# Attention with two units normalised and split together on 128 partitions

## The chip, the cores and the metric

The kernel runs on one core of one Trainium2 chip. The metric is the device time of that core in microseconds (us). The core has five engines with instruction streams of their own, ordered by semaphores: TensorE (PE, matmuls, with its weight loads listed as PEld), VectorE (DVE), ScalarE (ACT), GpSimd (POOL) and SyncE (SP, which here only issues transfers).

## The reference

The reference is one inference step of a two-layer trunk for 128 context tokens and 512 latent tokens with 1024 channels. Layer 0 has a convolution beside attention and a dense SwiGLU; layer 1 has windowed attention with a sink logit beside pooling, and a top-2-of-8 expert SwiGLU. Both attentions have 8 query heads and 2 key/value heads of 64 channels. What the change touches is the end of this function and its consumer:

```python
def attn_probs(s, sink):
    if sink is None:
        return jax.nn.softmax(s, axis=-1)
    sk = sink.astype(jnp.float32).reshape((1, N_KV_HEADS, GQA_GROUP) + (1,) * (s.ndim - 3))
    m = jnp.maximum(jnp.max(s, axis=-1, keepdims=True), sk)
    e = jnp.exp(s - m)
    return e / (jnp.sum(e, axis=-1, keepdims=True) + jnp.exp(sk - m))
...
p = attn_probs(jnp.concatenate([s_ctx, s_loc], axis=-1), sink).astype(v.dtype)
out = (jnp.einsum('bkgnql,bkld->bkgnqd', p[..., :n_ctx], v_ctx)
       + jnp.einsum('bkgnqw,bknwd->bkgnqd', p[..., n_ctx:], vw))
```

In layer 0 a latent query sees 256 cached and 512 latent keys, in layer 1 the cached ones and those within 128 tokens. Context queries see the 128 context keys only. The merged heads go, with the other mixer's channels, into one output projection.

## The kernel before

Activations lie with channels on partitions and tokens along the free axis. The projections' matmuls run on pairs of numbers: each fp32 operand is split into a rounded part ("hi") and the rest ("lo"), and three products of 128 x 128 weights are summed.

Attention works in ten **units** a layer. Units 0 to 7 are the latent tokens of one head each (512 columns), units 8 and 9 the context tokens of four heads each (4 x 128 columns). Unit u belongs to key/value head u % 2, and so to the partitions 0 to 63 or 64 to 127 (`unit_rows`, L415). For each unit:

- ACT copies the query into `qA` (L1300), DVE takes the rest into `qB` (L1712). PE multiplies queries and keys once for the row maxima (`max_scores`, L859), DVE reduces them (L1720), PE turns them into a row (`turn_max`, L877) and ACT writes that row into `qB` (L1305). All of this is done for the unit that comes next, between the key steps of the unit at work.
- For each tile of 128 keys PE makes the scores in one of two halves of `pm` (L890, L893, masks in L895), ACT takes the exponential (L1322), and PE multiplies with the values into the bank `po` (L910). The value tile has 64 columns of values and 64 columns of ones, so that half of `po`'s partitions hold the numerators and the other half the denominators, each repeated 64 times. In layer 1 a product with one row first adds the sink's share (L907); ACT has written that row into `tmpA` (L1312).
- After a unit's last key step ACT copies `po`, 128 x 512, to half of `tmpB` (L1336) and so frees `po` for the next unit's first value product. DVE takes the reciprocal of the denominators, 64 x 512, into the numerators' rows of `spread` (L1739) and multiplies (L1741). POOL splits the quotient into `mix_hi` (L593) and `mix_lo` (L595), from which the output projection reads.

ACT's order at the turn from unit u to u + 1 is: last exponential of u, `max_row` of u + 1, copy of `po`, first exponential of u + 1, query copies of u + 2. DVE runs `out(u)` after `prepare(u + 2)`, so a unit is normalised while the next one is computed; after the last `prepare` three units' `out` are left in a row. PE starts the output projection with channel tiles 4 to 7, which come from the other mixer, and waits for all units (`attended`, L937) before tiles 0 to 3.

PE, ACT and POOL run units 0 to 5 in a loop of three iterations with two units each (`units`, L440) and the rest as straight code; DVE has a loop over `out` of units 0 to 3 with the `prepare` beside it (L1751). Inside the loops, addresses and semaphore values are computed in registers.

Of the kernel before, what the change touches and what calls it, by code (L numbers as in the profile page):

```python
# [14 lines left out]
F32 = mybir.dt.float32  # L15
# [3 lines left out]
ALU = mybir.AluOpType  # L19
# [36 lines left out]
KEY_TILES = KEYS // P  # L56
UNITS = 10
CTX_UNITS = 8
STEPS = 8 * 6 + 2


# [84 lines left out]
def build(nc, xT_d, kept_d, mixer_d, route_d, iota_d, slots0_d, cond_d, condT_d, wsh_d, wmod_d, ws_d, y_d, newk_d, newv_d, rows_d, slots_d, gates_d):  # L146
    with ExitStack() as ctx:
# [276 lines left out]
                return q[rows, :, LAT:TOK]  # L424
            return q[rows, bass.ds(i + u // 2, 1), 0:LAT].rearrange("p a (b n) -> p (a b) n", b=4)

        def unit_mix(buf, u, i):
            rows, _ = unit_rows(u)
            if u >= CTX_UNITS:
                return buf[rows, 0:4, LAT:TOK]  # L430
            return buf[rows, bass.ds(i + u // 2, 1), 0:LAT].rearrange("p a (b n) -> p (a b) n", b=4)

        def blocks(a):
            return a.rearrange("p (b n) -> p b n", b=4)

        def att_out(u):

            return tB(u % 2, 512)

        def units(eng, unit):  # L440

            with eng.Fori(0, 3) as i:
                unit(0, 1, i)
                unit(1, 2, i)
            for u in range(6, UNITS):
                unit(u, u + 1 if u + 1 < UNITS else None, 0)

        def head(u, i):
# [85 lines left out]
        def _(pool):  # L534
# [30 lines left out]
            def attention(l):  # L565
                G = nc.gpsimd

                pool.wait_ge(tile_done, T_ATT[l])
                pool.wait_ge(mixer_in, 16)
                for g in range(2):  # L570
                    rows, others = unit_rows(g)
                    kc = mx("kc", l * PAST, PAST)[rows]
                    alone(G.tensor_copy(keysA[g][rows, 0:PAST], kc))
                    alone(G.tensor_copy(keysB[g][0:HD, 0:PAST], kc))
                    alone(G.tensor_tensor(keysA[g][others, 0:PAST], kc, keysA[g][rows, 0:PAST].bitcast(F32), ALU.subtract))
                    alone(G.memset(keysB[g][HD:HD + 1].bitcast(F32), -1.0))
                    alone(G.memset(vals[g][:, :, others], 1.0))
                    alone(G.tensor_copy(vals[g][:, 0:PAST // P, rows],
                                        mx("vc", l * PAST, PAST).rearrange("p (t n) -> p t n", n=P)[:, :, rows]))
                    alone(G.memset(den_row[HD:HD + 1, g, others], 1.0))  # L580

                    G.memset(den_row[HD:HD + 1, g, rows], 0.0).then_inc(out_kept, 1)
                    pool.wait_ge(out_kept, (UNITS + 2) * l + g + 1)
                alone(G.tensor_copy(masks_r[:, 0], mx("mprev")))
                alone(G.tensor_copy(masks_r[:, 1], mx("mnext")))
                G.tensor_copy(ident_r[:], ident).then_inc(cached_ready, 1)
                pool.wait_ge(cached_ready, l + 1)

                def unit(u, nu, i):
                    n, out = UNITS * l + u + 1, blocks(att_out(u)[unit_rows(u)[0]])  # L590
                    pool.wait_ge(out_ready, i * 2 + n)
                    pool.wait_ge(out_kept, i * 2 + ((UNITS + 2) * l + u + 2))
                    G.tensor_copy(unit_mix(mix_hi, u, i), out).then_inc(out_hi_done, 1)  # L593
                    pool.wait_ge(out_hi_done, i * 2 + n)
                    G.tensor_tensor(unit_mix(mix_lo, u, i), out, unit_mix(mix_hi, u, i).bitcast(F32), ALU.subtract  # L595
                                    ).then_inc(out_kept, 1)

                units(pool, unit)

            load_mods(1, 9)  # L600
            attention(0)
# [66 lines left out]
        def _(pe):  # L668
# [182 lines left out]
            def attention(l):  # L851
# [46 lines left out]
                def values(u, k, i):  # L898

                    tiles = attn_tiles(l, u)  # L900
                    t, b0, b1, _ = tiles[k]
                    x = key_step(l, u, k)
                    if k == 0:
                        pe.wait_ge(po_free, i * 2 + (O_ATT[l] + u))
                        if l == 1:
                            pe.wait_ge(sink_in, i * 2 + (u + 1))
                            mm(po, den_row[HD:HD + 1, u % 2], tA(u % 2, 512)[HD:HD + 1], start=True, stop=False)  # L907
                    pe.wait_ge(exp_done, i * 12 + (x + 1))
                    at = slice(b0 * P, b1 * P)
                    mm(po[:, at], vals[u % 2][:, t], probs[x % 3][:, at], start=k == 0 and l == 0, stop=k == len(tiles) - 1  # L910
                       ).then_inc(values_done, 1)
# [19 lines left out]
            def project_out(l):  # L931
                if l == 0:
                    pe.wait_ge(prod_lo, P_FFN)
                else:
                    pe.wait_ge(pm_free, M_NORM[3])

                def attended(kt):  # L937
                    if kt == 0:
                        pe.wait_ge(out_kept, (UNITS + 2) * (l + 1))


                slab(S_OUT[l], T_OUT[l], mix_hi, mix_lo, ready=attended, order=(4, 5, 6, 7, 0, 1, 2, 3))
                for n in range(1, 4):
                    slab(S_OUT[l] + n, T_OUT[l] + 2 * n, mix_hi, mix_lo)
# [212 lines left out]
        def _(act):  # L1157
# [139 lines left out]
            def attention(l):  # L1297
# [4 lines left out]
                def max_row(u, i):  # L1302
# [3 lines left out]
                    if l == 1:  # L1306

                        act.wait_ge(max_in, i * 2 + (UNITS * l + u + 1))
                        parts = 4 if u >= CTX_UNITS else 1
                        for b in range(parts):  # L1310
                            at = slice(b * 512 // parts, (b + 1) * 512 // parts)
                            last = A(tA(u % 2, 512)[HD:HD + 1, at], row[:, at].bitcast(F32), ACT.Exp,  # L1312
                                     bias=sinkcur[HD:HD + 1, u % 2, b:b + 1], scale=-SCALE)
                        last.then_inc(sink_in, 1)

# [9 lines left out]
                def unit(u, nu, i):  # L1325
# [6 lines left out]

                    last = key_step(l, u, len(attn_tiles(l, u)) - 1)
                    act.wait_ge(values_done, i * 12 + (last + 1))
                    act.wait_ge(out_kept, i * 2 + ((UNITS + 2) * l + u + 1))
                    A(att_out(u), po, ACT.Copy).then_inc(po_free, 1)  # L1336

                q_hi(0, 0)
                max_row(0, 0)
# [164 lines left out]
        def _(dve):  # L1504
# [201 lines left out]
            def attention(l):  # L1706
# [25 lines left out]
                    V.tensor_copy(sinkcur[:, u % 2], own)  # L1732
                    V.tensor_tensor(rowmax_r[:, u % 2], rowmax[:, u % 2], scaled_own, ALU.max).then_inc(max_ready, 1)

                def out(u, i):

                    rows, others = unit_rows(u)
                    dve.wait_ge(po_free, i * 2 + (O_ATT[l] + u + 1))
                    V.reciprocal(spread[rows, 0:512], att_out(u)[others]).then_inc(inverse_done, 1)  # L1739
                    dve.wait_ge(inverse_done, i * 2 + (UNITS * l + u + 1))  # L1740
                    V.tensor_tensor(att_out(u)[rows], att_out(u)[rows], spread[rows, 0:512], ALU.mult).then_inc(out_ready, 1)  # L1741

                def prepare(u, i):
                    q_lo(u, i)
# [1 line left out]
                    keep_maxima(u, i)  # L1746


                for u in range(3):
                    prepare(u, 0)  # L1750
                with dve.Fori(0, 2) as i:  # L1751
                    for u in range(2):
                        out(u, i)
                        prepare(u + 3, i)
                for u in range(4, UNITS):
                    out(u, 0)
                    if u + 3 < UNITS:
                        prepare(u + 3, 0)

            def add_tile(t, d, gate, it=0, tstep=0, dyn=None):  # L1760

# [458 lines left out]
```

## Time and profile before

| what | value |
|---|---|
| median of 3 runs (lowest, highest) | 1750.72 us (1750.49, 1754.04) |
| the profiled execution's own time | 1750.52 us |
| its span (first to last instruction) | 1748.8 us |
| mean granted TensorE clock | 0.949 of full |
| busy: PE, DVE, ACT, POOL | 1612.5, 1147.1, 673.5, 238.8 us |

The span is what the trace shows from the first to the last instruction; 1.7 us of the profiled execution lie around it. All times in rows are us from the start of the span, durations of single instructions in ns where that is said. An engine's busy share is an average over stages with different limits, so a change in one stage is read in that stage: which wait ends last there. PEclk is the clock that TensorE was granted, as a share of 2.4 GHz; it has two levels, 1.00 and 0.50, and a mean over a stretch lies between.

### The profile page before, as it was taken

The page shows a single profiled execution, that of the slowest core. Times are in us where ns is not written, and L with a number is a line of the kernel's source. Part 1 is how long each engine was busy: PE and PEld are TensorE (multiplying, and loading weights), DVE is VectorE, ACT ScalarE, POOL GpSimd, SP SyncE. Part 2 cuts the span into 40 slices and gives each one's busy share as a digit, 9 for nine tenths or more (in the row PEclk, how much of TensorE's full clock was granted, in tenths as well). Part 3 has the DMA queues.
Part 4 walks back from the last instruction along what each step waited for, and adds up shares of the span by engine and source line. Part 5 has one row for each costly group of instructions (what it writes and reads, how often), then busy time and mean ns, then how long its engine had stood idle before and what let it go on. Part 6 is the DMA issues. An engine that isn't in the chain of part 4 may idle for free.

```text
span 1748.8 us, 27174 instructions
## 1 busy us (share of the span) xinstructions
PE 1612.5 (92%) x10297; PEld 1473.2 (84%) x10297; DVE 1147.1 (66%) x1645; ACT 673.5 (39%) x903; POOL 238.8 (14%) x256
## 2 busy tenths in 40 slices
PE   6899899889999999999889898987999999999886
PEld 2898754789999999999889565876999999999785
DVE  5875467876456566656756456535777877777765
ACT  3312355124221221122332445234565565556562
POOL 0000101430000000000400212223011011001110
PEclk9999899889999999999899888887999999999997
DMA  9542000223334444443312000115776677667683
GB/s 366 180 146 106 28 0 1 94 100 109 108 122 150 156 147 159 153 146 132 102 57 73 3 0 1 49 72 192 275 258 222 221 229 268 203 237 262 207 304 114
DMA packets 45246, 251.55 MB, mean 144 GB/s; under 512 B 5584, under 2 KB 6368, under 8 KB 23296
## 3 DMA queue, kind: packets, MB, share of 16 engines
q1 hardware_dynamic: 28160, 192.16, 30.4%
q0 software_dynamic: 16448, 58.27, 11.0%
q8 instruction: 42, 0.69, 0.2%
q10 hardware_dynamic: 576, 0.26, 0.1%
q14 instruction: 20, 0.16, 0.0%
HBM read 237.01 MB, written 13.73 MB: 143 GB/s over the span
## 4 chain that ended last, share of the span: by engine, by line
PE 70%; DVE 9%; issue 9%; ACT 4%; DMA 4%; POOL 2%; SPq 1%; DVEq 0%; ACTq 0%; POOLq 0%
PE pp L682 38%; PE pp L1099 7%; PE popr L910 4%; PE pp L1100 3%; PE pm L682 2%; PE pp L864 2%; DVE tmpA L1578 1%; DMA mod_first<-in_wsh 1%; DMA out_y<-six,to_row 1%; PE pp L1020 1%; DVE h_lo L1590 1%; PE pp L1103 1%; ACT w_hi L1388 1%; PE popr L682 1%; DVE w_lo L1810 1%
## 5 line engine op out<-in xcount | busy, mean ns | idle before, releaser
L682 PE MATMUL pp<-h_hi,w_hi 128*128 128x320 f32 x1152 | 270.5, 316 | 23.5 <-DVE h_lo L1590 10.1
L682 PE MATMUL pp<-h_lo,w_hi 128*128 128x320 f32 x1152 | 265.1, 312 | 0.0
L682 PE MATMUL pp<-h_hi,w_lo 128*128 128x320 f32 x1152 | 264.4, 311 | 0.0
L1099 PE MATMUL pp<-g_hl,w_hi 128*128 128x384 f32 x784 | 232.1, 358 | 4.3 <-DVE g_hl L1952 4.3
L682 PEld LDWEIGHTS pp<-h_hi,w_hi 128*128 128x128 f32 x1152 | 195.0, 190 | 29.9 <-issue 25.4
L1810 DVE TENSOR_TENSOR w_lo<-raw,w_hi 128x2048 fp32r<-128x2048 f32 x81 | 184.9, 2286 | 27.0 <-ACT w_hi L1388 27.0
L1100 PE MATMUL pp<-g_hl,w_lo 128*128 128x192 f32 x784 | 197.7, 252 | 0.0
L682 PEld LDWEIGHTS pp<-h_lo,w_hi 128*128 128x128 f32 x1152 | 195.4, 190 | 0.0
L682 PEld LDWEIGHTS pp<-h_hi,w_lo 128*128 128x128 f32 x1152 | 195.0, 190 | 0.0
L1517 DVE TENSOR_TENSOR w_lo<-raw,w_hi 128x2048 fp32r<-128x2048 f32 x56 | 128.3, 2291 | 100.5 <-ACT w_hi L1165 100.4
L1165 ACT ACTIVATE w_hi<-raw 128x2048 fp32r<-128x2048 f32 x56 | 107.0, 1911 | 209.4 <-PE pp L682 205.3
L1533 DVE SCALAR_TENSOR_TENSOR dump<-modraw,scond 128x1024 f32<-128x1024 f32 x128 | 170.2, 1330 | 9.9 <-DVE dump L1533 5.5
L1388 ACT ACTIVATE w_hi<-raw 128x2048 fp32r<-128x2048 f32 x81 | 153.7, 1907 | 12.1 <-PE pp L682 6.7
L1099 PEld LDWEIGHTS pp<-g_hl,w_hi 128*128 128x128 f32 x784 | 149.1, 190 | 4.4 <-issue 4.4
L1100 PEld LDWEIGHTS pp<-g_hl,w_lo 128*128 128x128 f32 x784 | 150.9, 192 | 0.0
L910 PE MATMUL popr<-probs,vals 128*128 128x512 f32 (+2 forms) x200 | 109.9, 634 | 6.0 <-ACT probs L1322 6.0
L562 POOL DMA_DIRECT2D modraw<-in_wmod x78 | 41.4, 531 | 525.4 <-DVE dump L1533 438.3
L1720 DVE TENSOR_REDUCE rowmax<-pp 128x1 f32<-128x768 f32 (+3 forms) x80 | 58.8, 742 | 57.8 <-PE pp L864 30.4
L1764 DVE SCALAR_TENSOR_TENSOR xT<-pp,modv,xT 128x320 f32<-128x320 f32 (+2 forms) x120 | 45.1, 433 | 78.2 <-PE pp L682 78.2
L1322 ACT ACTIVATE probs<-pm 128x512 f32<-128x512 f32 (+2 forms) x100 | 54.5, 545 | 80.3 <-PE pm L895 46.8
L864 PE MATMUL pp<-keysA,qA 128*128 128x128 f32 (+2 forms) x192 | 69.4, 452 | 14.3 <-ACT qA L1300 6.1
L1810 DVE TENSOR_TENSOR w_lo<-scond,w_hi 128x2048 fp32r<-128x2048 f32 x27 | 61.8, 2288 | 30.5 <-ACT w_hi L1388 30.5
(305 smaller groups left out, 3193.2 us busy)
## 6 DMA issues: line engine op xcount, KB each, us to landing
raw<-in_ws SPq DMA_DIRECT2D x137, 1024.0 KB, 4.8
modraw<-in_wmod POOLq DMA_DIRECT2D x80, 512.0 KB, 3.5
scond<-in_ws SPq DMA_DIRECT2D x27, 1024.0 KB, 4.9
mod_first<-in_wmod SPq DMA_DIRECT2D x4, 1024.0 KB, 16.0
out_y<-x_rows SPq DMA_DIRECT2D x7, 512.0 KB, 6.8
mod_first<-in_wsh SPq DMA_DIRECT2D x3, 1024.0 KB, 12.1
xT<-in_xT SPq DMA_DIRECT2D x2, 1280.0 KB, 18.8
token_rows<-tok SPq DMA_DIRECT2D x5, 512.0 KB, 3.0
```

Of the source, the lines that this page charges most:

```text
L682: ins = mm(out[:, at_bank(lo, hi)], x, y[:, lo:hi], start=f, stop=end)
L864: last = mm(out[:, at:at + n], qA[u % 2][:, b * P:(b + 1) * P], keysA[u % 2][:, k0:k0 + n], start=True, stop=mask is None)
L910: mm(po[:, at], vals[u % 2][:, t], probs[x % 3][:, at], start=k == 0 and l == 0, stop=k == len(tiles) - 1).then_inc(values_done, 1)
L1099: ins = mm(out, w_hi[c % 3][a], both, start=kt == 0, stop=False)
L1100: mm(out[:, 0:CAP], w_lo[c % 3][a], g_hl[:, kt, 0], start=False, stop=False)
L1165: A(w_hi[s % 2][:], raw[s % 2][:], ACT.Copy).then_inc(w_hi_done, 1)
L1322: A(probs[x % 3][:, b0 * P:b1 * P], pm[:, x % 2 * 512 + b0 * P:x % 2 * 512 + b1 * P], ACT.Exp, scale=SCALE).then_inc(exp_done, 1)
L1388: A(w_hi[c0 % 3][:], raw[c0 % 4][:], ACT.Copy).then_inc(w_hi_done, 1)
L1517: V.tensor_tensor(w_lo[s % 2][:], raw[s % 2][:], w_hi[s % 2][:].bitcast(F32), ALU.subtract).then_inc(w_lo_done, 1)
L1533: V.scalar_tensor_tensor((dump if prod is None else prod)[:], w, 1.0, scond[:, x], ALU.mult, ALU.mult, accum_out=modv[:, bass.ds(at + n, 1 ...
L1720: V.tensor_reduce(rowmax[:, u % 2, b:b + 1], pp[t % 2][:, 0:n], AX, ALU.max).then_inc(tile_free[t % 2], 1)
L1810: V.tensor_tensor(w_lo[c0 % 3][:], raw[c0 % 4][:], w_hi[c0 % 3][:].bitcast(F32), ALU.subtract).then_inc(w_lo_done, 1)
```

## The change

Units are taken in five pairs (0 and 1, 2 and 3, ..., 8 and 9). ACT copies each unit's numerators and its denominators with two instructions of 64 x 512: the numerators to the unit's own rows of one buffer, the denominators to the same rows of a second one, so that the pair fills 128 partitions of both. The buffers are the halves of `tmpB` and `tmpA` in turn. DVE takes one reciprocal and one product of 128 x 512 for the pair, and POOL splits 128 x 512 at once, from `spread`. The sink's rows move from `tmpA` to row 64 of `k` and `v`. ACT waits for the product of the pair before last, DVE's product for POOL's split of the pair before. The loops over units on PE, ACT, POOL and DVE are gone: every unit is written out. DVE prepares four units ahead and then alternates one `out` and two `prepare`.

```diff
+PAIRS = UNITS // 2
-        def att_out(u):
-
-            return tB(u % 2, 512)
+        def pair_out(p):
+
+            buf = (tB, tA)[p % 2]
+            return buf(0, 512), buf(1, 512)
+
+        def pair_mix(buf, p):
+
+            if 2 * p >= CTX_UNITS:
+                return buf[:, 0:4, LAT:TOK]
+            return buf[:, p, 0:LAT].rearrange("p (b n) -> p b n", b=4)
+
+        def sink_row(u):
+
+            return (k, v)[u % 2][HD:HD + 1, 0:512]
...
         def units(eng, unit):
 
-            with eng.Fori(0, 3) as i:
-                unit(0, 1, i)
-                unit(1, 2, i)
-            for u in range(6, UNITS):
+            for u in range(UNITS):
                 unit(u, u + 1 if u + 1 < UNITS else None, 0)
...
+                for p in range(PAIRS):
+                    n, out = PAIRS * l + p + 1, blocks(spread[:, 0:512])
+                    pool.wait_ge(out_ready, n)
+                    pool.wait_ge(out_kept, (PAIRS + 2) * l + 2 + p)
+                    G.tensor_copy(pair_mix(mix_hi, p), out).then_inc(out_hi_done, 1)
+                    pool.wait_ge(out_hi_done, n)
+                    G.tensor_tensor(pair_mix(mix_lo, p), out, pair_mix(mix_hi, p).bitcast(F32), ALU.subtract).then_inc(out_kept, 1)
...
                     act.wait_ge(values_done, i * 12 + (last + 1))
-                    act.wait_ge(out_kept, i * 2 + ((UNITS + 2) * l + u + 1))
-                    A(att_out(u), po, ACT.Copy).then_inc(po_free, 1)
+                    if PAIRS * l + u // 2 >= 2:
+                        act.wait_ge(out_ready, PAIRS * l + u // 2 - 1)
+                    rows, others = unit_rows(u)
+                    num, den = pair_out(u // 2)
+                    A(num[rows], po[rows], ACT.Copy)
+                    A(den[rows], po[others], ACT.Copy).then_inc(po_free, 1)
...
-                def out(u, i):
-
-                    rows, others = unit_rows(u)
-                    dve.wait_ge(po_free, i * 2 + (O_ATT[l] + u + 1))
-                    V.reciprocal(spread[rows, 0:512], att_out(u)[others]).then_inc(inverse_done, 1)
-                    dve.wait_ge(inverse_done, i * 2 + (UNITS * l + u + 1))
-                    V.tensor_tensor(att_out(u)[rows], att_out(u)[rows], spread[rows, 0:512], ALU.mult).then_inc(out_ready, 1)
+                def out(p):
+
+                    num, den = pair_out(p)
+                    dve.wait_ge(po_free, O_ATT[l] + 2 * p + 2)
+                    V.reciprocal(den, den).then_inc(inverse_done, 1)
+                    dve.wait_ge(inverse_done, PAIRS * l + p + 1)
+                    dve.wait_ge(out_kept, (PAIRS + 2) * l + 2 + p)
+                    V.tensor_tensor(spread[:, 0:512], num, den, ALU.mult).then_inc(out_ready, 1)
...
-                for u in range(3):
+                for u in range(4):
                     prepare(u, 0)
-                with dve.Fori(0, 2) as i:
-                    for u in range(2):
-                        out(u, i)
-                        prepare(u + 3, i)
-                for u in range(4, UNITS):
-                    out(u, 0)
-                    if u + 3 < UNITS:
-                        prepare(u + 3, 0)
+                for p in range(PAIRS):
+                    out(p)
+                    for u in range(2 * p + 4, min(2 * p + 6, UNITS)):
+                        prepare(u, 0)
```

## Rows read from the trace of the kernel before

**Rows 1.** The page: busy time by engine; chain that ended last, by engine.

```profile
PE 1612.5 (92%) x10297; PEld 1473.2 (84%) x10297; DVE 1147.1 (66%) x1645; ACT 673.5 (39%) x903; POOL 238.8 (14%) x256
...
PE 70%; DVE 9%; issue 9%; ACT 4%; DMA 4%; POOL 2%; SPq 1%; DVEq 0%; ACTq 0%; POOLq 0%
```

**Rows 2.** Timeline, layer 0 turn: start, us, engine, line, op [idle before <-releaser].

```profile
284.08 0.60 ACT L1336 ACTIVATE tmpB<-popr 128x512 f32<-128x512 f32 x1 [0.32 <-PE popr L910]
...
284.57 0.59 ACT L1322 ACTIVATE probs<-pm 128x512 f32<-128x512 f32 x1
...
285.31 1.10 PE L910 MATMUL popr<-probs,vals 128*128 128x512 f32 x2 [0.35 <-ACT probs L1322]
```

**Rows 3.** Instructions by source line: ns min/median/max, first and last start, form.

```profile
L1336 ACT ACTIVATE tmpB<-popr x20: 597/597/597, 225.8 to 1102.4; 128x512 f32<-128x512 f32 x20
L1739 DVE RECIPROCAL spread<-tmpB x20: 3346/3346/3349, 235.3 to 1103.0; 64x512 f32<-64x512 f32 x20
```

**Rows 4.** Timeline of ACT, layer 0: copies and table loads.

```profile
236.66 0.60 ACT L1336 ACTIVATE tmpB<-popr 128x512 f32<-128x512 f32 x1 [0.33 <-PE popr L910]
237.28 1.28 ACT L1322 ACT_TABLE_LOAD   x1
...
250.09 0.60 ACT L1336 ACTIVATE tmpB<-popr 128x512 f32<-128x512 f32 x1 [0.40 <-PE popr L910]
...
260.92 0.60 ACT L1336 ACTIVATE tmpB<-popr 128x512 f32<-128x512 f32 x1 [0.33 <-PE popr L910]
261.54 1.28 ACT L1322 ACT_TABLE_LOAD   x1
...
273.26 0.60 ACT L1336 ACTIVATE tmpB<-popr 128x512 f32<-128x512 f32 x1 [0.40 <-PE popr L910]
```

**Rows 5.** Timeline of PE, layer 0, after the table loads.

```profile
239.22 1.97 PE L910 MATMUL popr<-probs,vals 128*128 128x512 f32 x2 [1.67 <-ACT probs L1322]
...
263.48 1.12 PE L910 MATMUL popr<-probs,vals 128*128 128x512 f32 x2 [1.65 <-ACT probs L1322]
```

**Rows 6.** Windows: length, busy PE PEld DVE ACT POOL, PEclk, DMA share, GB/s.

```profile
241.00:242.00 1.00, 1.00 (x4) 0.87 (x3) 1.00 (x1) 0.09 (x1) 0.66 (x1) 0.50 0.00 0
265.00:266.00 1.00, 1.00 (x5) 0.84 (x6) 1.00 (x1) 0.37 (x2) 1.00 (x1) 1.00 0.00 0
```

**Rows 7.** Timeline, end of layer 0's attention.

```profile
311.93 0.60 ACT L1336 ACTIVATE tmpB<-popr 128x512 f32<-128x512 f32 x1 [1.23 <-PE popr L910]
...
312.78 0.60 ACT L1322 ACTIVATE probs<-pm 128x512 f32<-128x512 f32 x1 [0.26 <-PE pm L893]
...
315.65 0.60 ACT L1336 ACTIVATE tmpB<-popr 128x512 f32<-128x512 f32 x1 [2.27 <-PE popr L910]
...
317.67 3.35 DVE L1739 RECIPROCAL spread<-tmpB 64x512 f32<-64x512 f32 x1
...
326.79 0.42 PE L682 MATMUL pp<-mix_hi,w_hi 128*128 128x320 f32 x1 [3.08 <-POOL mix_lo L595]
```

**Rows 8.** Windows, layer 0, after PE's restart.

```profile
329.00:330.00 1.00, 1.00 (x6) 1.00 (x5) 0.96 (x3) 0.00 (x0) 0.00 (x0) 0.50 0.63 123
```

**Rows 9.** Windows, layer 1, from one copy to the next.

```profile
1000.70:1012.20 11.50, 10.95 (x57) 7.42 (x56) 5.82 (x8) 5.99 (x12) 0.00 (x0) 1.00 0.00 0
1012.20:1025.50 13.30, 12.57 (x57) 8.40 (x56) 8.03 (x10) 5.85 (x12) 2.35 (x2) 0.87 0.00 0
...
1052.00:1063.70 11.70, 10.99 (x58) 7.42 (x56) 8.28 (x10) 6.02 (x12) 2.13 (x2) 1.00 0.00 0
```

**Rows 10.** Timeline, a turn in layer 1.

```profile
1012.15 0.60 ACT L1336 ACTIVATE tmpB<-popr 128x512 f32<-128x512 f32 x1
...
1012.88 1.12 PE L907 MATMUL popr<-tmpA,den_row 1*128 1x512 f32 x2 [0.49 <-ACT tmpB L1336]
```

**Rows 11.** Timeline, end of layer 1's attention.

```profile
1103.02 3.35 DVE L1739 RECIPROCAL spread<-tmpB 64x512 f32<-64x512 f32 x1 [0.80 <-ACT tmpB L1336]
```

**Rows 12.** Groups by line and form, DVE, layer 1's attention: busy us, mean ns | idle.

```profile
L1732 DVE COPY sinkcur<-kept 128x4 f32 x4 | 0.7, 170 | 0.9 <-DVE rowmax L1720 0.9
```

More of the change, by code:

```diff
@@ L425, in unit_q @@
             return q[rows, bass.ds(i + u // 2, 1), 0:LAT].rearrange("p a (b n) -> p (a b) n", b=4)
[L427 to L431, printed above, removed]
         def blocks(a):
             return a.rearrange("p (b n) -> p b n", b=4)
-        def att_out(u):
-            return tB(u % 2, 512)
+        def pair_out(p):
[7 more added lines that the diff above has]
+            return (k, v)[u % 2][HD:HD + 1, 0:512]
         def units(eng, unit):
-            with eng.Fori(0, 3) as i:
-                unit(0, 1, i)
-                unit(1, 2, i)
-            for u in range(6, UNITS):
+            for u in range(UNITS):
                 unit(u, u + 1 if u + 1 < UNITS else None, 0)
@@ L582, in attention @@
                     G.memset(den_row[HD:HD + 1, g, rows], 0.0).then_inc(out_kept, 1)
-                    pool.wait_ge(out_kept, (UNITS + 2) * l + g + 1)
+                    pool.wait_ge(out_kept, (PAIRS + 2) * l + g + 1)
                 alone(G.tensor_copy(masks_r[:, 0], mx("mprev")))
@@ L587, in attention @@
                 pool.wait_ge(cached_ready, l + 1)
[L589 to L598, printed above, removed]
+                for p in range(PAIRS):
[5 more added lines that the diff above has]
+                    G.tensor_tensor(pair_mix(mix_lo, p), out, pair_mix(mix_hi, p).bitcast(F32), ALU.subtract).then_inc(out_kept, 1)
             load_mods(1, 9)
@@ L906, in values @@
                             pe.wait_ge(sink_in, i * 2 + (u + 1))
-                            mm(po, den_row[HD:HD + 1, u % 2], tA(u % 2, 512)[HD:HD + 1], start=True, stop=False)
+                            mm(po, den_row[HD:HD + 1, u % 2], sink_row(u), start=True, stop=False)
                     pe.wait_ge(exp_done, i * 12 + (x + 1))
@@ L938, in attended @@
                     if kt == 0:
-                        pe.wait_ge(out_kept, (UNITS + 2) * (l + 1))
+                        pe.wait_ge(out_kept, (PAIRS + 2) * (l + 1))
                 slab(S_OUT[l], T_OUT[l], mix_hi, mix_lo, ready=attended, order=(4, 5, 6, 7, 0, 1, 2, 3))
@@ L1311, in max_row @@
                             at = slice(b * 512 // parts, (b + 1) * 512 // parts)
-                            last = A(tA(u % 2, 512)[HD:HD + 1, at], row[:, at].bitcast(F32), ACT.Exp,
+                            last = A(sink_row(u)[:, at], row[:, at].bitcast(F32), ACT.Exp,
                                      bias=sinkcur[HD:HD + 1, u % 2, b:b + 1], scale=-SCALE)
```

## Prediction

> **What bounds the kernel now.** I read the page first. TensorE (PE) is busy for 92% of the span, and the chain that ended last runs on PE for 70%, on VectorE (DVE) for 9% and on ScalarE (ACT) for 4% [rows 1]. The change touches only the two attention stages, so their limit counts, not the page's average. I therefore read the chain there as a timeline. In the key steps of a unit PE is the bound. At the turn from one unit to the next it is not. After the last value product of unit 5, ACT copies the result bank (284.08), then takes the exponential of the next unit's first scores (284.57), and PE, idle for 0.35, starts the next value products at 285.31 [rows 2]. ACT's copy thus lies on the path at every turn, 0.49 us from its start to that of the next instruction. Layer 1 has the same turn: PE's sink product waits 0.49 for that copy [rows 10]. DVE and GpSimd (POOL) work a unit behind and are waited for only at the end of layer 0, where the last of a queue of reciprocals starts at 317.67 although its data were copied from 315.65 on [rows 7].
>
> **The change part by part.**
>
> *The second copy.* Each unit now copies numerators and denominators apart: two ACT instructions of 64 x 512 in place of one of 128 x 512. A copy lasts 0.597 [rows 3]; what the next instruction sees is 0.49 [rows 2], because the first overlaps its successor. ACT's time follows columns, which stay 512, so I price the extra copy at 0.49. Bounds: 0.60 if nothing overlaps; nothing at all if PE were the later one. I exclude nothing below zero on the turn itself, since an instruction is added and none removed there. Layer 0 has eight turns on this chain, units 0 to 7: 8 x 0.49 = 3.92. At unit 8 the exponential (312.78) begins 0.85 after its copy (311.93), as it waits for PE [rows 7]; there only 0.98 - 0.85 = 0.13 is added. Unit 9's extra copy belongs to the tail below. Layer 1: nine turns, and at the end unit 9's reciprocal waits 0.80 for the copy [rows 11]: 10 x 0.49 = 4.9. Queued behind the extra copy on ACT are the exponential and the two copies of the next query, for which PE waits.
>
> *Straight code, ACT.* In layer 0 two iterations of the loop load the exponential's table again, 1.28 each, at 237.28 and 261.54 [rows 4], each between a copy and the exponential for which PE waits 1.67 and 1.65 [rows 5]. Copy to copy, those two units last 250.09 - 236.66 = 13.43 and 273.26 - 260.92 = 12.34; the unit between them lasts 10.83 [rows 4]. The first also has PE at 0.50 of its clock afterwards, the second at 1.00 [rows 6]. Without loops one load at the stage's head is enough: -2.60 - 1.51 = -4.11. Layer 1 has no load in its loops, so nothing goes there.
> The Trainium skill (ScalarE: Activation LUTs, What ACT_TABLE_LOAD costs) puts a switch at about 1.28 us for the load and 1.38 us for a drain, 2.66 together. The trace has the 1.28, but the load at 237.28 starts 0.02 after the copy ends, with no drain between. By the page's figure two loads would be an estimated 5.3 instead of 4.11, and the forecast 1.2 lower; the measured units decide.
>
> *Straight code, DVE.* In layer 1 four copies of the sink wait 0.9 in all behind computed addresses [rows 12], on the way to the row maxima for which PE waits at a unit's end: -0.9. Other loop bookkeeping shows no gain: in layer 0 units inside the loop last 10.83 and the turn outside it has the same 0.49. Bounds 0 to -1.3.
>
> *Half the reciprocals and splits.* A reciprocal takes 3.35 on 64 partitions [rows 3]; on 128 the columns are the same, so five replace ten per layer. Inside the stages they lie beside PE's key steps, so this is worth nothing there. DVE's new order runs a pair's reciprocal after the row maxima of the unit two behind it, where one ran before, so no maximum comes later. The new waits (ACT for the pair before last, DVE's product for POOL's last split) end a unit or more early. At layer 0's tail the queue goes: the last pair's reciprocal waits for unit 9's second copy. Shift of unit 9: 3.92 + 0.13 - 4.11 = -0.06. Start: 315.65 - 0.06 + 0.49 + 0.60 + 0.03 = 316.71, against 317.67: -0.96. The pair's product, POOL's split and PE's restart at 326.79 [rows 7] follow as before, so layer 0 ends 1.0 earlier. Without that cover (were the other pair's reciprocal late) it would start where it does now: 0.
>
> *TensorE's clock.* Before the restart at 326.79 PE idles 3.08 [rows 7], then shows 0.50, that is 1.2 instead of 2.4 GHz [rows 8], for some 3.4 us, costing about 1.7. The idle becomes 3.08 - 0.9 = 2.2. The two idles of 1.67 and 1.65 brought one fall and none [rows 5, 6], so 2.2 is open: I take half, -0.85, bounds -1.7 and 0. Layer 1 goes the other way. Two of the seven stretches from one copy to the next, 11.5 and 11.7 long, hold clock 1.00; the other five average about 0.87, and four of these last about 13.3, hence 13.3 - 11.6 = 1.7 for a fall [rows 9]. The idle at each turn doubles from 0.49 to 0.98. I give each of the two good stretches three chances in four to fall: +2.6, bounds 0 and +3.5.
>
> *Sum.* Layer 0: -1.0 - 0.85. Layer 1: +4.9 - 0.9 + 2.6. Together +4.75. The profiled execution took 1750.52 (span 1748.8 and 1.7 around it), the median of the three runs is 1750.72, so the same base serves: 1755.3. After attention the kernel is one chain bound by PE, so the shift reaches the end unchanged.
>
> **The rivals.**
> *The clock stays as it is in layer 1.* Then +4.75 - 2.6 = +2.15, 1752.7. For it: two turns with that idle kept the clock. Against: five did not.
> *More falls in layer 0.* Its turns idle 0.35 now and would idle 0.84. A fall costs 2.60 - 1.28 = 1.3; four of eight give +5.3, 1760.6. Against: an idle of 1.65 passed once [rows 5, 6].
> The Trainium skill (TensorE: Matmul & The Clock Gate, Part 1: The HAM clock gate) calls the slow clock the default, lifted by activity. It speaks against any added idle; the trace agrees in layer 1, where idles of 0.5 already precede the 0.50 stretches.
> *The clock recovers in layer 1 (the faster side).* Turns land at other moments, and stretches that now fall might keep 2.4 GHz, 1.7 each. Starting from +2.15, the time is faster by over 3.5 from the fourth such stretch on; all five give -8.5 + 2.15, 1744.4. For it: equal turns fell or not. Against: idle only grows.
> *The copy is not what PE waits for.* Then its 4.05 and 4.9 fall away, the tail moves to DVE's previous pair, and the time is about -2 to -5, 1747. Against: the waits that name the copy [rows 2, 10, 11].
>
> **How the numbers follow.** Forecast 0.48, clock unchanged 0.28, more falls in layer 0 0.10, clock recovers 0.09, copy off the path 0.05. A measurement of this kernel tells about 0.2%, 3.5 us, from no change. "Slower" takes most of the forecast (0.39) and all of the third (0.10): 0.49, and 0.01 from the rest. "Same" takes the rest of the forecast, most of clock unchanged, a little of the others: 0.38. "Faster": 0.12, from the last two. Range: below, +2.15 with both gains of the clock at layer 0's tail and loops at 1.3 gives +0.9, and 0.09 of recovery reaches further, so 1748.5; above, a copy of 0.60 (19 x 0.11 = +2.1) on both falls (+0.9) and half of the third case, 1760.
>
> **What would show it.** Right: 20 copies of 64 partitions more, the first turn at 0.98 from copy to exponential instead of 0.49; layer 0 units of 11.3 with no table load inside; ten reciprocals of 3.35; PE's restart after layer 0 near 325.8; layer 1 about 4 to 7 longer, with clock 0.87 also in its first and fifth stretches. Wrong: an exponential 0.49 after the first copy, reciprocals that grow with partitions, PE waiting for row maxima behind a pair's reciprocal, or layer 1 stretches that last 12 at full clock.

## The result and the profile after

The changed kernel takes 1762.07 us (median of 5, 1759.94 to 1766.71) against 1750.72 (1750.48 to 1754.04): ratio 1.0067, 95% interval 1.0051 to 1.0082. It is slower by 11.3 us. The forecast was slower by 4.6, and the range ended at 1760.0.

The page of the profiled execution (1761.21 us, span 1759.5) has the busy time by engine and the chain that ended last:

```profile
PE 1611.0 (92%) x10297; PEld 1469.7 (84%) x10297; DVE 1105.6 (63%) x1625; ACT 684.2 (39%) x921; POOL 216.9 (12%) x236
...
PE 28%; issue 7%; DVE 3%; ACT 3%; DMA 2%; POOL 1%; SPq 0%; DVEq 0%; POOLq 0%; ACTq 0%
```

VectorE (DVE) and GpSimd (POOL) lose 41 and 22 us of work against [rows 1] and the kernel is slower all the same: that work was beside TensorE (PE). The chain covers 44% of the span here, so its shares can't be set against those of before.

The turn after unit 5 of layer 0, as a timeline (start, us, engine, line):

```profile
286.15 0.59 ACT L1339 ACTIVATE tmpB<-popr 64x512 f32<-64x512 f32 x1 [0.32 <-PE popr L910]
...
286.75 0.59 ACT L1340 ACTIVATE tmpB<-popr 64x512 f32<-64x512 f32 x1
287.36 0.60 ACT L1322 ACTIVATE probs<-pm 128x512 f32<-128x512 f32 x1
...
288.10 1.10 PE L910 MATMUL popr<-probs,vals 128*128 128x512 f32 x2 [1.07 <-ACT probs L1322]
```

From the first copy to the exponential it is now 1.21, not 0.49 as in [rows 2], and PE idles 1.07 instead of 0.35. Both differences are 0.72. Each copy is as long as before, but neither overlaps its successor: the starts are 0.60 and 0.61 apart.

A turn in layer 1, on ScalarE (ACT) and on PE:

```profile
1016.73 0.59 ACT L1339 ACTIVATE tmpB<-popr 64x512 f32<-64x512 f32 x1
1017.33 0.59 ACT L1340 ACTIVATE tmpB<-popr 64x512 f32<-64x512 f32 x1
1017.95 0.60 ACT L1322 ACTIVATE probs<-pm 128x512 f32<-128x512 f32 x1
```

```profile
1017.97 1.12 PE L907 MATMUL popr<-k,den_row 1*128 1x512 f32 x2 [1.00 <-ACT tmpB L1340]
```

Here PE waits for the second copy's end: 1.24 after the first copy's start, where [rows 10] have 0.73.

Stretches of layer 1 from one unit's first copy to the next (length, busy time of PE, PEld, DVE, ACT, POOL, then the clock), the first and the fifth:

```profile
1003.07:1016.73 13.66, 12.59 (x58) 8.40 (x56) 3.95 (x7) 6.69 (x12) 0.00 (x0) 0.88 0.00 0
...
1057.69:1071.70 14.01, 12.58 (x58) 8.41 (x56) 6.83 (x9) 6.68 (x12) 1.88 (x2) 0.88 0.00 1
```

Both held clock 1.00 before [rows 9]; now all of the first six show 0.87 to 0.88. Below, a stretch with such a mean has fallen: part of it ran at 0.50.

The head of layer 0's attention on ACT, first before, then after:

```profile
211.98 0.58 ACT L1305 ACTIVATE qB<-popr 1x512 fp32r<-1x512 f32 x1 [8.93 <-PE popr L877]
212.58 1.28 ACT L1322 ACT_TABLE_LOAD   x1
213.87 0.60 ACT L1322 ACTIVATE probs<-pm 128x512 f32<-128x512 f32 x1
```

```profile
214.27 0.58 ACT L1305 ACTIVATE qB<-popr 1x512 fp32r<-1x512 f32 x1 [9.26 <-PE popr L877]
215.78 1.28 ACT L1322 ACT_TABLE_LOAD   x1 [0.93 <-PE pm L893]
217.08 0.60 ACT L1322 ACTIVATE probs<-pm 128x512 f32<-128x512 f32 x1
```

In the loop the load ran while the scores were still being computed. In straight code it stands behind the wait for them, so the first exponential comes 2.81 after the row's start instead of 1.89: +0.9. At the head of layer 1 the load stands right behind the row in both kernels.

The reciprocals into `tmpB`, by source line (ns min/median/max; the four into `tmpA` have the same median), and the end of layer 0's attention (timeline, then one window after PE's restart):

```profile
L1743 DVE RECIPROCAL tmpB<-tmpB x6: 3344/3346/3354, 250.1 to 1114.0; 128x512 f32<-128x512 f32 x6
```

```profile
319.23 0.59 ACT L1339 ACTIVATE tmpB<-popr 64x512 f32<-64x512 f32 x1 [1.28 <-PE popr L910]
319.83 0.59 ACT L1340 ACTIVATE tmpB<-popr 64x512 f32<-64x512 f32 x1
...
320.45 3.35 DVE L1743 RECIPROCAL tmpB<-tmpB 128x512 f32<-128x512 f32 x1 [2.83 <-ACT tmpB L1340]
...
329.46 0.56 PE L682 MATMUL pp<-mix_hi,w_hi 128*128 128x320 f32 x2 [3.23 <-POOL mix_lo L598]
```

```profile
331.00:332.00 1.00, 1.00 (x6) 1.00 (x5) 0.96 (x3) 0.00 (x0) 0.35 (x1) 0.50 0.01 0
```

The last reciprocal starts as soon as its data are there, and the restart follows the last unit's first copy by 10.23, not by 11.14 as in [rows 7]. PE's idle is no shorter, though, and the 0.50 after it is still there as in [rows 8].

Once in each layer PE also waits for a row maximum as it did not before. At the turn from unit 6 to unit 7 in layer 0 (timelines of DVE and PE):

```profile
296.42 0.17 DVE L1730 CAST rowmax_r<-rowmax 128x4 fp32r<-128x4 f32 x1 [0.46 <-DVE rowmax L1724]
...
296.64 0.41 PE L877 MATMUL popr<-ident_r,rowmax_r 128*1 128x128 f32 x4 [0.34 <-DVE rowmax_r L1730]
```

DVE idles 0.46 between its last reduction and this cast, PE waits 0.34, and the stretch lasts 11.85 where the five before it last 11.49 to 11.51. The fifth stretch of layer 1 has the same (14.01 for some 13.65). DVE runs nothing else in the 0.46, so no reciprocal is in the way, and the straight kernels with the old order have no such stretch; what delays the cast was not found.

**Where the 10.7 us between the two profiles lie.** 2.28 stand ahead of the attention: PE's first score product is at 208.40 instead of 206.12. The change doesn't touch that work, and the profiles of the experiments have 0.4 to 2.6 there (the one below that runs the changed code with one exponential more has 0.4), so I take it as scatter between executions. From that product to layer 0's first copy: +0.52; first to last copy of layer 0 (89.81 to 90.59): +0.78; last copy to restart: -0.91; restart to layer 1's first copy: -0.25; first to last copy of layer 1 (101.74 to 109.76): **+8.02**; the rest: +0.26.

### The profile page after: what moved, and what is told of

Read it like the earlier page. It is cut to its first block and busy times, and to the rows that moved or that the text cites. A ratio compares the mean times of both kernels' runs of the same rounds, so it can differ in the third digit from the quotient of the medians.

```text
span 1759.5 us, 26772 instructions
## 1 busy us (share of the span) xinstructions
PE 1611.0 (92%) x10297; PEld 1469.7 (84%) x10297; DVE 1105.6 (63%) x1625; ACT 684.2 (39%) x921; POOL 216.9 (12%) x236
## 3 DMA queue, kind: packets, MB, share of 16 engines
q0 software_dynamic: 16448, 58.27, 10.8%
## 5 line engine op out<-in xcount | busy, mean ns | idle before, releaser
L1537 DVE SCALAR_TENSOR_TENSOR dump<-modraw,scond 128x1024 f32<-128x1024 f32 x128 | 170.2, 1329 | 10.5 <-DVE dump L1537 5.5
L864 PEld LDWEIGHTS pp<-keysA,qA 128*128 128x128 f32 x192 | 40.0, 231 | 51.1 <-issue 20.0
```

The lines of the kernel that those rows point to most:

```text
L864: last = mm(out[:, at:at + n], qA[u % 2][:, b * P:(b + 1) * P], keysA[u % 2][:, k0:k0 + n], start=True, stop=mask is None)
L1537: V.scalar_tensor_tensor((dump if prod is None else prod)[:], w, 1.0, scond[:, x], ALU.mult, ALU.mult, accum_out=modv[:, bass.ds(at + n, 1 ...
```

## The experiments

Theory A: the loss is the second copy, because a copy of 64 partitions does not overlap a neighbour on other partitions, and because the longer turn makes PE's clock fall. Rival B: the copy costs the 0.49 of the forecast, and what is missing comes from the straight code or from the pair order. All runs shared runs of the kernel before, with medians of 1749.2 to 1749.8.

For every kernel that was timed, its median, and from the profile of one execution the times between the starts of the units' first copies, from the first to the last unit, and how many of the first six stretches of layer 1 held clock 1.00:

| kernel | us | layer 0 | layer 1 | held |
|---|---|---|---|---|
| before | 1750.7 | 89.81 | 101.74 | 2 |
| after | 1762.1 | 90.59 | 109.76 | 0 |
| before, two 64-row copies | 1770.0 | 95.25 | 110.80 | 0 |
| before, 128-row copy twice | 1766.7 | 93.58 | 109.87 | 0 |
| before, two 256-column copies | 1754.8 | 90.36 | 101.60 | 3 |
| before, straight | 1744.2 | 85.40 | 95.60 | 5 |
| after, one copy | 1770.6 | 93.22 | 103.05 | 2 |
| straight, two 64-row copies | 1763.3 | 92.03 | 109.97 | 0 |
| straight, 128-row copy twice | 1760.2 | 90.24 | 108.86 | 0 |
| straight, early table load | 1743.2 | 85.29 | 95.65 | 5 |
| after, early table load | 1762.3 | 91.25 | 111.53 | 0 |

The columns compare the attention stages; they don't add up to the medians. Leaving out the one-copy kernel, whose delays lie elsewhere too, each median stands 1 to 6 us higher against the kernel before's than the two columns say. In the profiles 0.4 to 2.6 of that lie ahead of the attention; the rest is open, and may be that the one profile of the kernel before is not typical in where its time lies.

### One part alone: the copy in two halves

```
-                    A(att_out(u), po, ACT.Copy).then_inc(po_free, 1)
+                    A(att_out(u)[0:HD], po[0:HD], ACT.Copy)
+                    A(att_out(u)[HD:P], po[HD:P], ACT.Copy).then_inc(po_free, 1)
```

> The kernel before, with its copy of the result bank made as two copies of 64 partitions (rows 0 to 63, then 64 to 127) into the same places; nothing else changes. Theory A (a 64-partition ACT instruction does not overlap a neighbour on other partitions): from the first copy to the next exponential 1.2 us instead of 0.49, so 0.72 more at each of 18 turns that PE waits for (8 in layer 0, 10 in layer 1), +13, and 0 to 3.5 more where layer 1's two full-clock stretches fall: 1763.5 to 1767. Rival B (an extra ACT instruction costs 0.49 whatever its partitions; the rest of the change's loss lies in straight code or in the pair order of DVE and POOL): 0.98 from copy to exponential, +9 to +12.3: 1759.5 to 1763.

Measured: 1770.00 (1769.47 to 1771.39), ratio 1.0114 (1.0097 to 1.0131). Its ACT at a turn of layer 0 (timeline):

```profile
239.14 0.59 ACT L1336 ACTIVATE tmpB<-popr 64x512 f32<-64x512 f32 x1 [0.33 <-PE popr L910]
239.75 0.59 ACT L1337 ACTIVATE tmpB<-popr 64x512 f32<-64x512 f32 x1
240.35 1.28 ACT L1322 ACT_TABLE_LOAD   x1
```

The steps of 0.61 and 0.60 are there in the old code, without pairs and without straight code. The time is above what theory A gave. Between first and last copies the profile has +5.4 in layer 0 and +9.1 in layer 1, whose last two good stretches fall too; these 14.5 are theory A's 13 to 16.5. The rest of the +20 lies outside the units (1.3 ahead of the attention, 1.6 between the layers, 1.7 behind in the profile) and was not explained.

### One part alone: the whole copy, twice

```
+                    A(po_again[:], po, ACT.Copy)
                     A(att_out(u), po, ACT.Copy).then_inc(po_free, 1)
```

> The kernel before, with the result bank copied twice, each time 128 x 512 (the first copy goes to a spare buffer that nobody reads); nothing else changes. Theory A: 128-partition copies overlap as before, 0.98 from the first copy to the exponential, 0.49 more a turn: +9 to +12.3, and 4 us less than the 64-partition split. Rival B: the same time as the 64-partition split.

Measured: 1766.73 (1765.36 to 1771.02), ratio 1.0095 (1.0078 to 1.0113). ACT at the same turn:

```profile
240.11 0.60 ACT L1337 ACTIVATE po_again<-popr 128x512 f32<-128x512 f32 x1 [0.33 <-PE popr L911]
240.61 0.59 ACT L1338 ACTIVATE tmpB<-popr 128x512 f32<-128x512 f32 x1
```

A second copy of 128 partitions costs the forecast's 0.50 (layer 0's first stretch: 11.33 for 10.82). Still the kernel loses 17, 3.3 less than with two halves where theory A had 4 less, and more than its 9 to 12.3: 3.8 lie in layer 0 and 8.1 in layer 1, the rest again outside the units. Rival B's equal time did not come either. So the loss has two parts: the overlap, and the clock.

### The same rows in two halves of the columns

```
+                    A(att_out(u)[:, 0:256], po[:, 0:256], ACT.Copy)
+                    A(att_out(u)[:, 256:512], po[:, 256:512], ACT.Copy).then_inc(po_free, 1)
```

> The kernel before, with the copy made as two of 128 x 256 (columns 0 to 255, then 256 to 511). Theory A: both keep the overlap; a 128 x 256 exponential lasts 0.38, so some 0.29 from start to start, 0.58 from first copy to exponential, 0.1 more a turn: +1 to +4. Rival B: each added instruction costs what it cost above less the columns, 0.49: +5 or more.

Measured: 1754.75 (1751.56 to 1757.01), ratio 1.0025 (1.0014 to 1.0035). The two copies start 0.28 apart, a turn is 0.09 longer, and layer 1 keeps its clock in three stretches, as theory A had it. The time does not follow: +5.4 is above theory A's +4 and in rival B's range. The units have only 0.4 of it (+0.55 in layer 0, -0.14 in layer 1); in the profile 1.9 lie ahead of the attention and 2.6 behind layer 1's, and why is open. At the turn an extra instruction as such costs little; the 512 columns it streams and the lost overlap cost.

### One part alone: straight code

```
-            with eng.Fori(0, 3) as i:
...
+            for u in range(UNITS):
...
-                with dve.Fori(0, 2) as i:
...
+                for u in range(UNITS):
```

> The kernel before with the loops over units written out on PE, ACT, POOL and DVE and nothing else. Theory A: the two table loads inside layer 0 go (-4.1), DVE's computed addresses in layer 1 go (-0.9), but the one load at the stage's head now comes behind ACT's wait for the scores (+0.9): -4, 1746.6. Rival B: straight code is where the loss comes from (instructions fetched late, the load at the head, the stage's later start): no gain, or a loss of up to 4.

Measured: 1744.19 (1742.24 to 1745.89), ratio 0.9965 (0.9952 to 0.9977): **faster than both kernels**. Layer 0 gains 4.4 between its copies, close to the 4.11 of the two table loads. Layer 1 gains 6.1, where 0.9 was foreseen. Together that is 10.5; the profiled execution gains 8.2 in its span and the median 5.2. Its first, third and fifth stretches (windows):

```profile
998.30:1009.72 11.42, 10.94 (x58) 7.41 (x56) 5.78 (x8) 6.00 (x12) 0.00 (x0) 1.00 0.00 1
1021.14:1032.55 11.41, 10.93 (x58) 7.41 (x56) 8.26 (x10) 5.99 (x11) 2.21 (x2) 1.00 0.00 0
1043.95:1056.98 13.03, 12.57 (x58) 8.46 (x56) 8.34 (x10) 5.99 (x11) 2.21 (x2) 0.87 0.00 0
```

Five of six hold clock 1.00; the one that falls gives the price of a fall with nothing else different, 13.03 - 11.41 = 1.62. Straight code therefore holds a gain that the changed kernel does not show. At these turns PE idles 0.41 in straight code, 0.48 in the kernel before.

### Straight code with either second copy

The edits are those of the first two experiments, on straight code.

> The kernel before with its loops written out and with the copy as two copies of 64 partitions, unit order and per-unit normalising as before. Theory A: the first copy to the last takes what it takes in the changed kernel, +5.2 in layer 0 (turns longer by 0.73) and +14.2 in layer 1 (0.73 per turn and some 1.5 per stretch for the clock) over straight code alone: 1744.2 + 19.4 = 1763.6, 1761 to 1766. Rival B (price 0.49 per copy, the rest of the loss is the pair order): 1744.2 + 9.8 = 1754.

> The kernel before with its loops written out and the 128x512 copy made twice, the first time into a spare buffer. Turns longer by 0.49. Theory A (the idle at the turn decides about the clock, and 0.49 more is enough): 10 x 0.49 = 4.9 less some cover in layer 0, 4.9 in layer 1 and six stretches of layer 1 that fall from full to half clock at 1.6: 1744.2 + 9.8 + 9.6 = 1763.6 at most, 1759 to 1763.6. Rival C (only the longer idle of the 64-partition copies makes the clock fall, 0.49 does not): 1754, with layer 1 stretches near 11.9 at full clock.

Measured: 1763.29 (1761.73 to 1764.40), ratio 1.0077 (1.0064 to 1.0091), and 1760.18 (1758.63 to 1761.12), ratio 1.0060 (1.0046 to 1.0074). One stretch of layer 1 of each (windows):

```profile
1018.65:1032.29 13.64, 12.56 (x58) 8.48 (x56) 7.99 (x10) 6.57 (x13) 2.38 (x2) 0.87 0.00 1
```

```profile
1016.53:1030.06 13.53, 12.58 (x58) 8.38 (x56) 8.06 (x10) 6.35 (x13) 2.19 (x2) 0.87 0.01 1
```

Straight code with the two halves takes the changed kernel's time within the intervals, and all six stretches have fallen: theory A's 1763.6 for rival B's 1754. Rival C falls as well: 0.49 more at the turn is enough for every stretch of layer 1 to fall. The idle alone does not order the kernels, though: where nothing else holds PE up, five stretches hold with turns of 0.41, two with 0.48, three with 0.55 (the two copies of 256 columns), and none in the kernels with 0.88 and more; in layer 0 the changed kernel's turns idle 1.07 and none of units 1 to 7 falls. The two parts can now be read apart. A fallen stretch is 13.64 with the halves, 13.53 with the whole copy twice, and 13.03 with one copy: a second copy costs 0.61 or 0.50 in layer 1. The clock costs 1.62 on top in each stretch that would have held, and there are five. Between first and last copy the halves cost 6.6 in layer 0 and 14.4 in layer 1.

### The change with its second copy undone

```
-                    A(num[rows], po[rows], ACT.Copy)
-                    A(den[rows], po[others], ACT.Copy).then_inc(po_free, 1)
+                    A(pair_out(u // 2)[u % 2], po, ACT.Copy).then_inc(po_free, 1)
...
+                        V.reciprocal(spread[rows, 0:512], own[others]).then_inc(inverse_done, 1)
```

> The changed kernel with ACT's second copy undone: each unit's bank is copied whole (128x512, one instruction) into its own half of the pair's buffers, and DVE takes two reciprocals of 64 partitions and two products per pair; GpSimd's pair split, the pair order on DVE and the straight code stay. Theory A (the second copy with what it does to the turn and the clock is all of the loss; pair order costs nothing): about the straight-code time of 1744.2, 1742 to 1747, layer 0 units of 10.8, layer 1 stretches near 11.4. Rival B (the pair order makes row maxima or buffers late, and the second copy costs only its 0.49 x 20 = 9.8): 1762.1 - 9.8 = 1752, with PE waiting for DVE's row maxima at the units' ends.

Measured: 1770.59 (1767.66 to 1774.68), ratio 1.0114 (1.0099 to 1.0130): both theories missed, and the kernel is 8.5 slower than the changed one. DVE at a turn, and PE behind it (timelines):

```profile
248.87 3.35 DVE L1744 RECIPROCAL spread<-tmpB 64x512 f32<-64x512 f32 x1
252.25 0.68 DVE L1746 TENSOR_TENSOR spread<-tmpB,spread 64x512 f32<-64x512 f32 x1
252.95 3.35 DVE L1744 RECIPROCAL spread<-tmpB 64x512 f32<-64x512 f32 x1
...
257.66 2.67 DVE L1722 TENSOR_REDUCE rowmax<-pp 128x1 f32<-128x768 f32 x3
```

```profile
258.65 0.61 PE L864 MATMUL pp<-keysA,qA 128*128 128x512 f32 x2 [2.34 <-DVE rowmax L1722]
```

Two reciprocals in a row hold the row maxima back, and PE waits 2.34 for them; the stretch lasts 14.83 for 10.77, part of it at the low clock. At the end of layer 0 four reciprocals run one after another, the third after a wait of 2.08 for GpSimd's split, which this edit puts ahead of the reciprocal; PE's restart comes 18.07 after the last copy instead of 10.23. So the pair order costs little in the changed kernel only because the 128-partition reciprocal halves the work in it. Where the turn was not held up the copy's price is seen again: layer 1 takes 103.05 for 109.76.

### The table load taken off the head

```
                 q_hi(0, 0)
+                A(turn_warm[:], eps[:], ACT.Exp)
```

> The kernel before with its loops written out and a 128x1 exponential issued on ACT at each attention stage's head, before the first row maximum, so that the exponential's table is loaded before the first scores are there. Theory A (in straight code the load at the stage's head lies on the path, 1.28 behind a wait of 0.93): 1744.2 - 1.3 to - 2.6 = 1741.6 to 1742.9. Rival D (the first exponential waits for DVE's row maximum or for PE anyway, or the extra switch back to the copies' table costs as much): 1744 to 1745.5.

> The changed kernel with a 128x1 exponential issued on ACT at each attention stage's head, so that the table is loaded before the first scores. Theory A (the load that straight code puts behind the wait for the scores costs 0.9 to 1.5 in layer 0 and about 1 in layer 1): 1762.1 - 1.0 to - 2.5 = 1759.6 to 1761.1. Rival (what it gives at the head is lost at the next clock fall): 1761.5 to 1763.

Measured: on straight code 1743.18 (1738.94 to 1746.25), ratio 0.9965 (0.9951 to 0.9979), against 1744.19 without; on the changed kernel 1762.32 (1761.29 to 1763.31), ratio 1.0069 (1.0053 to 1.0085), against 1762.07. The load is gone from the head in both traces (on straight code the first exponential is 1.53 after the row, for 2.81), but neither time differs by more than its scatter. In the second case the profile has a longer layer 1 against it. Its fifth and sixth stretches (windows):

```profile
1056.55:1070.54 13.99, 12.56 (x58) 8.44 (x56) 6.91 (x9) 6.69 (x13) 1.88 (x2) 0.88 0.00 1
1070.54:1085.80 15.26, 14.19 (x58) 9.47 (x56) 5.81 (x8) 6.56 (x13) 0.00 (x0) 0.78 0.00 0
```

The sixth stays at the low clock for longer: 15.26 where the changed kernel has 13.63. The gain at the head is real in the trace, and its worth in the time was not shown.

### Which copies overlap

Straight code with another series of copies at each unit's turn (lo = rows 0 to 63, hi = 64 to 127, full = all).

> Straight code, with a different series of copies of the result bank at the turn of each unit (rows 0-63 = lo, 64-127 = hi, all 128 = full; the first of a series goes to a spare buffer where there are more than needed): unit 1 lo, lo, hi; unit 2 full, lo, hi; unit 3 hi, hi, lo; unit 4 lo, full; unit 5 hi, full; unit 6 lo, hi; unit 7 full, full; the others full. Each is followed by the 128-partition exponential. Theory A (an ACT instruction starts before its predecessor has ended only where both have the same partitions): steps of 0.49 in lo to lo, hi to hi, full to full; 0.60 in lo to hi, hi to lo, full to lo, lo to full, hi to full, and from the last half copy to the exponential. Rival E (64 partitions are slow as such): 0.60 for every step out of a 64-partition copy, lo to lo and hi to hi too, and 0.49 from full to lo.

One run, 1764.78; only its steps count. ACT at the turns of units 1 to 5 (a row with x2 holds two copies):

```profile
239.97 0.59 ACT L1339 ACTIVATE po_again<-popr 64x512 f32<-64x512 f32 x1 [0.32 <-PE popr L908]
240.47 1.18 ACT L1341 ACTIVATE tmpB<-popr 64x512 f32<-64x512 f32 x2
241.68 0.60 ACT L1320 ACTIVATE probs<-pm 128x512 f32<-128x512 f32 x1
...
251.96 0.60 ACT L1339 ACTIVATE po_again<-popr 128x512 f32<-128x512 f32 x1 [0.33 <-PE popr L908]
252.45 1.18 ACT L1341 ACTIVATE tmpB<-popr 64x512 f32<-64x512 f32 x2
...
263.94 0.59 ACT L1339 ACTIVATE po_again<-popr 64x512 f32<-64x512 f32 x1 [0.32 <-PE popr L908]
264.43 1.18 ACT L1341 ACTIVATE tmpB<-popr 64x512 f32<-64x512 f32 x2
265.52 0.58 ACT L1320 ACTIVATE probs<-pm 128x512 f32<-128x512 f32 x1
...
275.76 0.59 ACT L1339 ACTIVATE po_again<-popr 64x512 f32<-64x512 f32 x1 [0.32 <-PE popr L908]
276.26 0.58 ACT L1341 ACTIVATE tmpB<-popr 128x512 f32<-128x512 f32 x1
...
287.00 0.59 ACT L1339 ACTIVATE po_again<-popr 64x512 f32<-64x512 f32 x1 [0.32 <-PE popr L908]
287.61 0.60 ACT L1341 ACTIVATE tmpB<-popr 128x512 f32<-128x512 f32 x1
```

Lo to lo is 0.50 and hi to hi 0.49, so 64 partitions are not slow as such: rival E falls. But full to lo is 0.49 and lo to full 0.50, where theory A had 0.60, and hi to full is 0.61. Lo, hi, exponential takes 1.21 for its two steps, and hi, lo, exponential 1.09, that is one step with overlap and one without. What fits all of them is the first row, not the set of rows: two of these copies overlap when both start at the same row, and a change between row 0 and row 64 costs 0.11 to 0.12. In the changed kernel source or destination changes its first row twice at each turn.

These copies all read PSUM (`po`) and write SBUF. The query copies, which read SBUF and write `qA` from row 0, show that each memory counts by itself. In the kernel before, behind the exponential at 284.57 [rows 2] and at a turn of layer 1:

```profile
285.19 1.28 ACT L1300 ACTIVATE qA<-q 64x512 fp32r<-64x512 f32 x2
...
1012.64 0.59 ACT L1322 ACTIVATE probs<-pm 128x512 f32<-128x512 f32 x1
1013.12 1.27 ACT L1300 ACTIVATE qA<-q 64x512 fp32r x2
```

The exponential reads PSUM from row 0. In layer 0 the step to the query copy is 0.61 to 0.63 at every unit, whether the query starts at row 0 or 64: ACT's last read of SBUF was the query before, on the other rows. In layer 1 the sink's instruction (L1312) has just read row 64 of SBUF, and the step is 0.47 to 0.50 for queries from row 64 and 0.61 to 0.62 for those from row 0. So what fits all these steps is a comparison with the row from which the same memory was last read, and with the row last written.

## Why the prediction was wrong

The direction and the place were right: the second copy lies on the path at each turn and the loss is in layer 1. The overlap that its price rests on, and several sizes, were not.

**The step that failed is the price of the second copy**, "0.49, because the first overlaps its successor". That overlap was read from two instructions that start at the same row [rows 2]; the new copies change the row. The trace of the kernel before already held steps without overlap, 0.62 from that exponential to the query copy. Measured: 0.72 in layer 0 and 0.61 in layer 1. This adds 8 x 0.23 + 10 x 0.12 = 3.0. The stated bound of 0.60 per copy was too low for layer 0, since the step out of the second copy lost its overlap too.

**Straight code on ACT** (-4.11) was right: the two loop units went from 13.43 and 12.34 to 11.49 each, which is -2.79, or -4.2 without their second copies' 1.44. What was missed is the load's new place at the head of layer 0, +0.9 in the trace.

**Straight code on DVE** (-0.9) was right in size: in the straight kernel a fallen stretch lasts 13.03, where the second to the fourth lasted 13.27 to 13.31, and the fifth, which held, went from 11.65 to 11.41; that is about 0.25 each in four. Whether DVE's addresses or the other engines' loops made it was not tried apart. That it also keeps the clock in three more stretches (6.1 gained in layer 1) was not seen, and the second copy gives all of that back: five stretches at 1.62.

**The clock in layer 1** (+2.6, as two falls at three chances in four): both fell, at the straight kernel's 1.62 each 3.2, so +0.6. With that, 0.61 a copy, straight code's 0.08 and 0.24 and the late maximum's 0.36 the first stretch should have grown by 2.15 and the fifth by 2.35; they grew by 2.16 and 2.36.

**The clock at the restart** (-0.85) failed: the idle before it is 3.23, not 2.2. The restart came 0.91 sooner after the last copy, but PE's work ahead of the wait ended 1.06 sooner (7.00 for 8.06): its clock was 1.00 over the first 3 us behind that copy, and 0.72 over the first 4 in the kernel before. +0.85.

**Layer 0's tail** (-0.96) was right: -0.91, and so was the reciprocal of 3.35 on 128 partitions. "No maximum comes later" held for all but one unit in each layer, where it came some 0.35 late: +0.7 that the sum does not have. The one-copy kernel showed what the rest rests on: the halving pays for the pair order.

**The rival of more falls in layer 0** did not come: the turns idle 1.07 there, and units 1 to 7 keep clock 1.00.

The forecast's +4.75 with these five corrections (3.0, 0.9, 0.6, 0.85, 0.7) is +10.8, that is 1761.3 for the measured 1762.07. That it comes so near is partly luck. From the attention's start on the profiles differ by 8.4, less than these 10.8, mainly because the last two units of layer 0 are shorter than forecast (10.80 for 11.11 before, in spite of their second copies) and because only 0.52 of the head's 0.9 is left at the first copy. The difference to the 11.3 of the medians is within what executions scatter ahead of the attention, and is left open. Open too is why the computed loops lose the clock where straight code keeps it. The range's upper end was also set below its own working: +4.75, +2.1, +0.9 and half of 5.3 are +10.4, 1760.9, not 1760.

**By its own test** the prediction named 0.98 from copy to exponential (1.21 came), units of 11.3 in layer 0 (11.50), the restart near 325.8 (329.46, and 327.2 without the shift ahead of it) and stretches one and five at 0.87 (0.88, both).

## What to carry to other kernels

Splitting an instruction that lies on a turn between engines is priced by the step to its neighbours, and that step must be read from neighbours that start at the same rows as the new ones will. Where some stretches of a stage already fall to TensorE's lower clock, as in layer 1, half a microsecond more idle at each turn can cost more through the clock (1.62) than by itself (0.5 to 0.6); an edit that removes idle and one that adds it should then be timed apart, as here, where the straight code alone is 0.35% faster and the second copies turned that into 0.67% slower.

## What the runs showed of the hardware

An ACT instruction overlaps the one before by about 0.1 us (0.597 long, 0.49 from start to start) where it reads PSUM or SBUF from the row from which that memory was last read, and writes from the row last written; between row 0 and row 64 the steps are 0.60 to 0.63. The Trainium skill (VectorE: DVE Perf Modes, Two Vector instructions with no wait between them) has such a rule for VectorE, as a model: an instruction whose input or output starts in another group of 32 partitions than the last one that read, or wrote, the same memory is held until every earlier instruction has finished. The steps of the last experiment and of the query copies agree with it on ACT, for rows 0 and 64. The Trainium skill (ScalarE: Activation LUTs, What ACT_TABLE_LOAD costs) says that back-to-back ACTIVATEs overlap by about 93 ns, without this condition; the trace has 107 ns where they do.

The reciprocal takes 3346 ns on 128 partitions as on 64 [rows 3]. At the head of layer 0 the table load stands behind the wait of the instruction that needs it in straight code (0.93 idle, then 1.28), and ahead of it in the loop.
